# Twenty subtractions moved from VectorE to GpSimd in the gate stage of a PEER encoder layer

## The edit

All 20 subtractions that VectorE made between its batches of one-hots in `dense_gates` are given to GpSimd, which makes the four of the next turn as soon as each one's cast is there. VectorE keeps the one-hots alone. Nothing else changes.

```diff
+        @block.gpsimd
+        def _(pool):
+            def turn(r, after, last=False):
+                for n in range(0 if last else FILL):
+                    fill.low(pool, early(r + 1), n)
+
+            all_turns(pool, turn)
+
         @block.vector
         def _(dve):
...
-            def turn(r, after, last=False):
+            def turn(r):
                 for x in range(2 * BATCHES):
                     n = x % HB
                     t0 = ROW_TOK + (r * 2 * BATCHES + x) * BATCH
...
                     for o in range(BATCH):
                         dve.tensor_scalar(hot_i[n][:, o], keep["iota"][:], cols[:, 0, ds(t0 + o, 1)], cols[:, 2, ds(t0 + o, 1)],
                                           ALU.is_equal, ALU.mult).then_inc(hot, 1)
-                    if x in (1, 3) and after is not START:
-                        fill.low(dve, early(r), 2 + x // 2)
-                    if x in (5, 7) and not last:
-                        fill.low(dve, early(r + 1), (x - 5) // 2)
-
-            all_turns(dve, turn)
+
+            turns(dve, TURNS, turn)
```

## The computation

```python
def peer_layer(h, w_q, keys_a, keys_b, expert_u, expert_v):
    ...                                   # scores, two-stage top-k: idx (experts), gates
    def block(args):
        hb, ib, gb = args
        u = expert_u[ib]
        act = jax.nn.gelu(jnp.einsum('td,thkd->thk', hb, u), approximate=False)
        vv = expert_v[ib]
        return jnp.einsum('thk,thkd->td', gb * act, vv)
```

## Where the time went without the edit

| | us |
|---|---|
| time before, median of 3 (lowest to highest) | 1788.14 (1787.75 to 1792.6) |
| the profiled execution: its time, its span | 1792.6, 1790.9 |
| busy over the span: PE, DVE, ACT, POOL | 1613.6, 1355.7, 655.1, 553.5 |
| gate stage: first `hot_j` starts, last `hot_i` ends | 734.06, 911.98 |
| expert stage: first instruction of VectorE (L1655) | 923.81 |
| PE / DVE busy in 770 to 800 us, and in 800 to 830 us | 30.00 / 30.00, 30.00 / 30.00 |
| granted TensorE clock in 735 to 770 us, in 770 to 890 us | 0.90, 1.00 |
| TensorE waited for `hot_i`, in all | 8.0, in 6 waits, all before 770 us |
| VectorE copy of 128x64 (L1233), shortest, longest | 0.20, 1.67 |
| VectorE tensor_scalar of 128x512 (L1305), tensor_tensor of 128x1024 (L1319) | 0.43, 1.21 |

### Its profile

The page is one execution under the profiler, slowest core; times in us unless marked ns, Lnnn a source line. Parts: engine busy times, 40 slices in busy tenths (PEclk is TensorE's granted clock), DMA queues, the critical chain, the costliest instruction groups (busy, mean ns, idle before and its releaser), DMA issues. The chain is left out here.

```text
span 1790.9 us, 24536 instructions
## 1 busy us (share of the span) xinstructions
PE 1613.6 (90%) x8101; PEld 1403.1 (78%) x8101; DVE 1355.7 (76%) x2670; ACT 655.1 (37%) x999; POOL 553.5 (31%) x419
## 2 busy tenths in 40 slices
PE   3799999788999972699979999999999999999995
PEld 2687655667898962699967888899999999999994
DVE  6754333737999999899946777778787788888888
ACT  2323365335443221334424333333333333333332
POOL 1241033135455422000010111134444454454542
PEclk8899899898999986899989999999999999999998
DMA  8363300004333310265569999999999999999994
GB/s 339 128 274 106 141 1 1 16 9 148 123 142 119 137 64 18 103 250 225 214 238 328 301 323 306 325 314 342 325 357 335 331 353 338 335 350 336 339 321 141
DMA packets 154042, 398.20 MB, mean 222 GB/s; under 512 B 12624, under 2 KB 78304, under 8 KB 150624
## 3 DMA queue, kind: packets, MB, share of 16 engines
q1 hardware_dynamic: 117088, 262.82, 41.5%
q0 software_dynamic: 36864, 134.23, 20.6%
HBM read 358.73 MB, written 38.27 MB: 222 GB/s over the span
## 5 line engine op out<-in xcount | busy, mean ns | idle before, releaser
L1520 POOL DMA_INDIRECT row<-in_u_rows,row_index x128 | 144.8, 1131 | 576.3 <-DVE row_dots L1626 336.7
L1531 ACT CAST v_hi<-v_raw 128x1024 fp32r<-128x1024 f32 x128 | 134.7, 1052 | 380.7 <-issue 359.1
L1734 PE MATMUL ps_y<-v_hi,w_hi 128*128 128x512 f32 x768 | 239.9, 393 | 9.2 <-DVE w_lo L1597 9.2
L1738 PE MATMUL ps_y<-v_hi,w_lo 128*128 128x512 f32 x768 | 238.1, 391 | 0.0
L1736 PE MATMUL ps_y<-v_lo,w_hi 128*128 128x512 f32 x768 | 238.0, 391 | 0.0
L1520 POOL DMA_INDIRECT row<-in_v,row_index x128 | 174.9, 1366 | 177.5 <-DVE y_row L1644 158.7
L1620 DVE TENSOR_TENSOR v_lo<-v_raw,v_hi 128x1024 fp32r<-128x1024 f32 x128 | 156.4, 1222 | 68.8 <-ACT v_hi L1531 68.8
L1005 PE MATMUL ps_u_early<-h_hi,u_hi_early 128*128 128x384 f32 x448 | 156.0, 348 | 52.9 <-PEq L1024 33.1
L1722 PE MATMUL ps_a<-h_hi,u_lo 128*128 128x384 f32 x576 | 193.4, 336 | 0.0
L1720 PE MATMUL ps_a<-h_hi,u_hi 128*128 128x384 f32 x576 | 193.3, 336 | 0.0
L1721 PE MATMUL ps_a<-h_lo,u_hi 128*128 128x384 f32 x576 | 193.0, 335 | 0.0
(11 more groups left out here) (281 smaller groups left out, 3173.1 us busy)
## 6 DMA issues: line engine op xcount, KB each, us to landing
v_raw<-in_v SPq DMA_DIRECT2D x128, 512.0 KB, 6.3
u_raw<-in_u SPq DMA_DIRECT2D x72, 512.0 KB, 5.4
u_raw_early<-in_u SPq DMA_DIRECT2D x56, 512.0 KB, 5.2
w_ada<-in_w_ada SPq DMA_DIRECT2D x12, 2048.0 KB, 8.5
gate_tiles<-g_tile SPq DMA_DIRECT2D x12, 2048.0 KB, 6.4
gates<-gate_tiles SPq DMA_DIRECT2D x32, 768.0 KB, 9.8
activations<-u_act_early SPq DMA_DIRECT2D x56, 192.0 KB, 1.9
act<-activations SPq DMA_DIRECT2D x56, 192.0 KB, 5.5
```

What stands on the lines that cost most here:

```text
L1520: pool.indirect_dma_start(out=row[q % GS][:], out_offset=None, in_=table[q // PICKS], in_offset=bass.IndirectOffsetOnAxis(ap=rows["index"] ...
L1734: pe.matmul(out, hi, v_hi[i % VS][:, c], start=first, stop=False)
L1738: last = pe.matmul(out, lo, v_hi[i % VS][:, c], start=False, stop=end)
```

## On the chip

Run time went up by 1.2%.

| | before | after |
|---|---|---|
| median (us) | 1789.12 (4 runs, with those beside the change) | 1810.01 (1809.86 to 1811.68) |
| ratio to before, 95% interval | | 1.0116 (1.0098 to 1.0134) |
| span of the profiled execution (us) | 1790.9 | 1810.7 |
| first `hot_j` starts, last `hot_i` ends (us) | 734.06, 911.98 | 731.49, 931.74 |
| the one-hots take (us) | 177.9 | 200.2 |

The change made the kernel slower by 1.2%, all of it in the gate stage: the one-hots take 22.3 us more, and the expert stage after them is as long as it was. (The two profiled executions differ ahead of the gate stage as well: GpSimd's first early subtraction starts at 422.14 us before and at 419.41 us after. So the gate stage begins 2.6 us earlier, and the spans differ by 19.8 us only.)

What follows compares the result with a forecast made beforehand. TensorE was taken to bound the gate stage narrowly until holds put VectorE behind: 153.1 us of rounds plus 43.4 us of holds end 18.6 us later, the expert stage starts about 17 us later, giving 1805 us, range 1787 to 1812 us.

Steps and rivals of the forecast that it cites:

- What bounds the stage: Gate stage: TensorE's 7.73 us a period bounds over VectorE's 7.51 us, so relief of VectorE alone gains about 2 us.
- The main cause: Gate stage: GpSimd's 20 subtractions hold VectorE's one-hots, 43.4 us in all; slower given 0.76.
- Which instructions are held: Gate stage one-hots: both `hot_j` (two-input tensor_tensor) and `hot_i` (tensor_scalar from SBUF) were expected to be held.
- The length of one hold: Each GpSimd subtraction costs VectorE 2.17 us, taken from four subtractions beside VectorE multiplies in the retrieval stage.
- The sum: Gate stage: 153.1 us of rounds plus 43.4 us of holds, one-hots end 18.6 us later, expert stage about 17 us later.
- VectorE's wait for TensorE: Gate stage one-hots: no term for it; only 48 rounds of 3.19 us and 20 holds of 2.17 us were counted.
- the end of the stage: TensorE's tail after the last one-hot keeps its length, less a fraction of a microsecond; 18.6 us later becomes about 17 us.
- The way to the other side: Gate stage rival: `hot_i` not held, `hot_j` loses about 1 us per subtraction, TensorE still bounds, 1787 us or no change; same 0.18.

## Looking back

### Why the prediction was right, and where it was short

**What bounds the stage: right.** It was predicted that TensorE bounds the regular turns by a narrow margin, 7.73 us for two batches and one block's product, against 7.51 us of VectorE's work for them, so that VectorE's relief alone would bring some 2 us. With the 20 subtractions left out on both engines the kernel took 1788.13 us against 1789.48 us, and VectorE, 22.8 us lighter, waited 21.0 us for TensorE.

**The main cause: right, and now shown.** The change made the kernel 20.9 us slower (1810.01 us against 1789.12 us) because each of GpSimd's 20 subtractions, which read and write SBUF, stops VectorE's one-hots for about 2.09 us (a hold). The one-hots are `hot_j`, one instruction a batch, and `hot_i`, eight; batches of eight `hot_i` take 4.22 us beside one and 2.13 us without. Together that is 41.8 us (busy time of `hot_i` 144.1 us instead of 102.3 us), while only 22.8 us of subtractions left VectorE. Twenty unused subtractions on GpSimd, added to the kernel before, gave the same 144.1 us and 1831.89 us against 1789.48 us, so the lateness of GpSimd's results is not the cause. With the row of numbers that the one-hots compare with moved from SBUF to PSUM nothing was stopped (longest `hot_i` 406 ns instead of 2443 ns), and the same move of subtractions made the kernel 11.8 us faster (1800.85 us against 1812.66 us).

**Which instructions are held: half right.** The prediction had both kinds of one-hot held. All 20 holds fell on `hot_i`; the longest `hot_j` took 1229 ns, as before. It is GpSimd that waits for a running `hot_j`: its record grew from 2.34 to 3.00 us, and the hold then falls on the `hot_i` behind. The sum doesn't change by this, as it counts 20 holds wherever they fall.

**The length of one hold: right.** Predicted were 2.17 us, from four GpSimd subtractions beside VectorE's multiplies in the retrieval stage; measured were 2.09 us. The prediction took it over from a two-input multiply to a tensor_scalar with one input tensor, on the strength of a VectorE copy of 64 elements that took 1.25 us instead of 0.20 us beside GpSimd. (The longest of these copies, at 498.54 us, took 2.12 us and not 1.67 us as in the table before, which is nearer still to a whole hold.) This was the prediction's least sure step, and it held. The Trainium skill ("SBUF — State Buffer", section "Who interferes with whom") names copies, casts and tensor_scalars from SBUF among the instructions that can take the interface shared with GpSimd, and two-input ones as held against GpSimd instructions that read SBUF. The traces agree: `hot_i` waited 2.09 us for a subtraction, and a subtraction waited 0.66 us for `hot_j`. The same section of the Trainium skill says too that an instruction with at most one SBUF input does not contend, unless it runs in a mode that uses both of VectorE's ways into SBUF. The run with the row in PSUM agrees, 2.63 us a batch with and without GpSimd.

**The sum: short by some 4 us.** Predicted was 17 us more than before, 1805 us; the medians differ by 20.9 us, with an interval of 17.5 to 24.0 us. Two terms were mis-sized.

The first is VectorE's wait for TensorE. It was taken as nothing once VectorE is behind, so the one-hots were to take 153.1 us for 48 batches and 43.4 us of holds, 196.5 us; they took 200.2 us. The holds were a little smaller than their term (41.8 us), but VectorE waited 4.7 us in 6 waits, against 0.2 us before. 153.1 + 41.8 + 4.7 gives 199.6 us. Four of the waits are of 0.3 us: the subtractions don't come evenly, and between two groups of them VectorE catches up with TensorE. The other two, 1.83 and 1.63 us, lie where TensorE had waited 2.3 and 2.4 us for a held batch and its granted clock then fell to 1.2 GHz; where the same wait left the clock at 2.4 GHz, VectorE waited 0.31 us. So the holds also cost time through TensorE's clock, by an estimate 2.8 us here. The prediction had no term for this.

The second is the end of the stage. The prediction took 1.6 us off the 18.6 us, naming a lag of TensorE of only a fraction of a microsecond. No row shows 1.6 us: from the end of the last `hot_i` to GpSimd's first gather it is 12.6 us before and after, so nothing came off.

**The way to the other side** was that `hot_i` is not held, only `hot_j` is, and the time stays at 1787 us. The traces show the reverse in this stage. `hot_i` went free only in the kernels with the row in PSUM.

TensorE's granted clock also fell in the first turn, the first 64 tokens of the stage (0.76 of 2.4 GHz in 735 to 770 us, 0.90 before), where three subtractions in a row stopped one batch for 6.2 us (8.31 us instead of 2.13 us) and TensorE waited. This did not cost anything that can be seen in that turn: 33.9 us is what VectorE's own rounds and four holds make.

### What to carry to other kernels

Before work goes from VectorE to GpSimd, read in the trace how long VectorE's instructions take beside GpSimd's elsewhere in the kernel, and divide the lengthening by the number of GpSimd instructions: that is an estimate of the price of each. Compare it with the time of VectorE that the move frees. Here 1.14 us of VectorE's time was traded for 2.09 us of standing still. In this case the move paid only with the compared row in PSUM, where the price was nothing; operands in other places were not tried. Relief of an engine that is level with another brings next to nothing by itself, 1.35 us here.

### What the runs showed of the hardware

- A hold falls on one instruction, not on all of them: for each subtraction one `hot_i` grows to about 2.4 us, and the others keep 0.33 to 0.36 us. In a page's mean (448 ns instead of 336 ns) this looks like a general slowing; shortest, median and longest (327, 339, 2443 ns) tell it apart.
- A close stream of VectorE instructions does not shut GpSimd out: its subtractions, 2.34 us at the shortest, took 2568 ns in the mean beside `hot_i` and `hot_j`, and those of the run with 20 unused ones 2974 ns, where VectorE had its own subtractions to make as well.
- A batch of eight `hot_i` costs 2.63 us with its tensor input in PSUM, and 2.13 us with it in SBUF.
- After a wait of 2.3 us for a held batch TensorE's granted clock fell to 1.2 GHz in one turn (0.50 in 875.0 to 877.5 us) and stayed at 2.4 GHz in another. Sixteen gate matmuls took 2.76 us in the one and 2.29 us in the other.
